# Loading the experts' w2 from ScalarE's own DMA queue instead of the sync engine's

**Profile.** The page is one execution under the profiler, slowest core; times in us unless marked ns, Lnnn a source line. Parts: engine busy times, 40 slices in busy tenths (PEclk is TensorE's granted clock), DMA queues, the critical chain, the costliest instruction groups (busy, mean ns, idle before and its releaser), DMA issues. The chain is left out here.

```text
span 1772.8 us, 21734 instructions
## 1 busy us (share of the span) xinstructions
PE 1509.0 (85%) x7021; PEld 1139.5 (64%) x7021; DVE 1049.6 (59%) x1535; ACT 781.1 (44%) x1343; POOL 362.5 (20%) x415
## 2 busy tenths in 40 slices
PE   5997994899998869876999999957974699999981
PEld 4796654799998758643766766723662566766750
DVE  4551892477776733243677777639345677677654
ACT  4234852355655741123655555512122355555530
POOL 2000001211211000111333443411010233443430
PEclk9998996999999989997999999976997799999995
DMA  5000003101000040266699999938032499999957
GB/s 194 30 21 0 1 1 94 37 1 36 1 1 1 1 190 1 100 278 232 246 364 356 361 356 350 358 136 356 1 121 109 173 357 350 357 367 362 353 210 290
DMA packets 87617, 316.95 MB, mean 179 GB/s; under 512 B 23105, under 2 KB 41195, under 8 KB 60408
## 3 DMA queue, kind: packets, MB, share of 16 engines
q1 hardware_dynamic: 64793, 265.65, 39.6%
q0 software_dynamic: 19296, 33.60, 5.0%
q10 hardware_dynamic: 3456, 16.78, 2.3%
HBM read 298.13 MB, written 54.53 MB: 199 GB/s over the span
## 5 line engine op out<-in xcount | busy, mean ns | idle before, releaser
L88 DVE TENSOR_TENSOR w_lo_e<-w_raw,w_hi_e 128x2048 fp32r<-128x2048 f32 x128 | 292.5, 2293 | 105.5 <-ACT w_hi_e L1690 105.4
L1690 ACT ACTIVATE w_hi_e<-w_raw 128x2048 fp32r<-128x2048 f32 x124 | 237.3, 1921 | 59.2 <-DMA w_raw<-in_expert_w 58.2
L1653 PE MATMUL ps<-w,hiddenT_e 128*128 128x512 f32 x512 | 235.9, 604 | 8.5 <-DVE hiddenT_e L1737 8.5
L1673 PE MATMUL ps<-w_hi_e,xT_hi_e 128*128 128x512 f32 x512 | 206.6, 404 | 0.0
L1673 PE MATMUL ps<-w_hi_e,xT_lo_e 128*128 128x512 f32 x512 | 200.7, 392 | 0.0
L1673 PE MATMUL ps<-w_lo_e,xT_hi_e 128*128 128x512 f32 x512 | 200.3, 391 | 0.0
L1653 PEld LDWEIGHTS ps<-w,hiddenT_e 128*128 128x128 f32 x512 | 98.8, 193 | 109.0 <-issue 104.2
L88 DVE TENSOR_TENSOR xT_lo_e<-ps,xT_hi_e 128x512 fp32r<-128x512 f32 x132 | 85.1, 686 | 87.5 <-ACT xT_hi_e L1696 87.5
L1598 POOL DMA_INDIRECT y_rows<-y_block_e,scatter_rows x64 | 64.9, 1014 | 351.0 <-DVE y_block_e L1742 316.6
L1701 ACT ACTIVATE y_block_e<-ps 128x512 f32<-128x512 f32 x64 | 38.2, 598 | 194.5 <-PE ps L1653 194.5
L888 PE MATMUL ps<-w_qkv_hi,hT_mix_hi 128*128 128x384 f32 x256 | 91.8, 359 | 26.8 <-DVE w_qkv_lo L88 26.8
(11 more groups left out here) (327 smaller groups left out, 2908.2 us busy)
## 6 DMA issues: line engine op xcount, KB each, us to landing
w_raw<-in_expert_w SPq DMA_DIRECT2D x128, 1024.0 KB, 14.0
w<-in_expert_w SPq DMA_DIRECT2D x64, 1024.0 KB, 8.8
h_rows<-h_ffn SPq DMA_DIRECT2D x16, 512.0 KB, 15.1
y_by_token_mix<-y_rows SPq DMA_DIRECT2D x8, 1024.0 KB, 12.4
w_fourier_dft<-fourier_rows SPq DMA_DIRECT2D x4, 2048.0 KB, 25.1
y_by_token<-y_rows ACTq DMA_DIRECT2D x8, 1024.0 KB, 10.1
w_qkv_raw<-in_w_in SPq DMA_DIRECT2D x12, 512.0 KB, 5.4
w_ssd_raw<-in_w_in SPq DMA_DIRECT2D x5, 1024.0 KB, 5.6
```

The costliest lines, as they stand in the source:

```text
L88: return e.tensor_tensor(out=out, in0=a, in1=b, op=op)
L1653: last = nc.tensor.matmul(g.ps[:, 5 + half, :], hT[:, j, :], w2s[:, s, j, half * HALF:(half + 1) * HALF], start=j == 0, stop=j == 1)
L1673: last = nc.tensor.matmul(g.ps[:, s, :], a[:, s, j, :], b[s][:, :, j, :], start=j == 0 and n == 0, stop=j == KT - 1 and n == 2)
L1690: nc.scalar.activation(wh[s][:, n, :, :], raw[:, s, n, :, :], ACT.Copy).then_inc(whr, 1)
```

**Old kernel.**

- time, median of 3: 1773.66 us (1772.59 to 1774.59)
- the profiled execution: its time, its span: 1774.64 us, 1772.8 us
- TensorE busy in the span: 1509.0 us, 85%
- VectorE, ScalarE, GpSimd busy: 1049.6, 781.1, 362.5 us
- expert stages, by w2's down matmuls: the first and the second lie within 856.9 to 1731.6 us together
- TensorE, VectorE, ScalarE, GpSimd busy in 1500 to 1600 us: 99.54, 71.18, 55.20, 40.18 us
- granted clock, DMA share, rate in 1500 to 1600 us: 1.00, 0.93, 360 GB/s
- w1 and w3 (`w_raw`): 128 loads of 1 MB: 14.0 us from issue to landing
- w2 (`w`): 64 loads of 1 MB: 8.8 us from issue to landing

**Task.**

```python
def expert_dispatch(xf, expert_idx, gates, w1, w3, w2):
    # the 2 x 1024 assignments, sorted by expert and padded to blocks of 128 rows
    ...
    def run_block(args):
        xblk, e = args                                    # 128 x 1024
        hid = jax.nn.silu(xblk @ w1[e]) * (xblk @ w3[e])  # 128 x 256
        return hid @ w2[e]                                # 128 x 1024
    yb = lax.map(run_block, (xb, block_expert)).reshape(p_rows, d)
    ...
```

**Modification.** The sync engine's program keeps w1 and w3 only. ScalarE issues w2 of block k + 1 on its own DMA queue, at the end of its step k, behind its copy of y of block k - 1. The condition on `yr` is the same. For the blocks whose expert is known only at run time, ScalarE reads the expert's number itself. `load_w2` is unchanged.

```diff
@@ sync engine
-            def down_w(k, s, m):
-                x = expert_of(k, m)
-                wait(sp, yr, k - 1)
-                load_w2(sp, e, x, s)
-
             def step(i, s, m):
 
                 k = 2 * i + s
-                if s == 0:
-                    for_next(sp, i, m, lambda: w13(k + 2, s, m))
-                    down_w(k + 1, 1 - s, m)
-                else:
-                    for_next(sp, i, m, lambda: (w13(k + 2, s, m), down_w(k + 1, 1 - s, m)))
+                for_next(sp, i, m, lambda: w13(k + 2, s, m))
 
             sp.wait_ge(e.routed, 1)
             pairs(sp, step)
@@ ScalarE
                 nc.scalar.activation(sg[:, s, :], g.ps[:, s, 0:HID], ACT.Silu).then_inc(sil, 1)
                 if not (isinstance(k, int) and k == 0):
                     copy_y(k - 1, 1 - s, 16 * (i - 1 + s))
-
+                if s == 0:
+                    down_w(k + 1, 1 - s, m)
+                else:
+                    for_next(act, i, m, lambda: down_w(k + 1, 1 - s, m))
+
+            def down_w(k, s, m):
+                x = k if m is None else act.value_load(g.block_expert[0:1, bass.ds(k, 1)], min_val=0, max_val=EXPERTS - 1)
+                wait(act, yr, k - 1)
+                load_w2(act, e, x, s)
+
+            act.wait_ge(e.routed, 1)
             pairs(act, step, lambda m: copy_y(2 * m + 1, 1, 16 * m))
```

**Outcome.** Faster: a run takes 0.80% less time than it did.

The changed kernel takes 1758.82 us (median of 4, 1758.23 to 1762.17) against 1773.74 us (median of 4). The ratio is 0.9920, 95% interval 0.9903 to 0.9937: 14.9 us or 0.8% faster. The profiled execution of the changed kernel is the slowest of its four (1762.17 us, span 1760.4 us); its first copy of y comes 2.1 us later than in the kernel before (862.9 against 860.8 us). In another execution of the same kernel, of 1756.8 us, it comes at 857.4 us, so the 2.1 us are no effect of the change.

A forecast was written before the change was run, and what follows sets the result against it. It took TensorE and the DMA both to run nearly full in the 64 expert-stage blocks. Of at best 64 x 0.24 = 15 us it took half, 7 us, with ScalarE's added issue mostly hidden: 1767 us, range 1757 to 1777.

The forecast's parts named there:

- The path: In the 64 expert-stage blocks, TensorE waits 0.24 us each for the hidden tile, late through w3's load, rounding and split.
- The earlier issue: On the sync engine, w1 goes out about 4 us sooner and w3 about 1 to 2 us sooner.
- The size: Over 64 expert blocks, at best 15 us goes; half taken, 7 us, as part of the lateness may be rate.
- the upper bound: In the expert stages, the whole 0.24 us of each block goes: 64 x 0.24 = 15 us.
- The room to fill: While the sync engine waited, the DMA engines fell to a share of 0.58, so there is room for earlier loads.
- ScalarE's extra issue: One w2 issue per block after the copy of y, 0.33 us, perhaps 0.5 us with address arithmetic, mostly hidden.
- The strongest other side: w2's second queue takes bandwidth from w1 and w3, its issue delays ScalarE's splits: 0.15 us more per block, 1783 us; slower 0.13.

**Why the kernel became faster, and what the prediction had right and wrong.**

The main cause: before, TensorE stood waiting for the hidden tile in many blocks, because w1 and w3 of that block had landed late; a block took 10.26 us on average where TensorE's own work takes 10.02 us. After the change no block waits for a load in mid-stage, and all but the third (10.10 us) and the last of each stage take 10.01 to 10.03 us. Two things make the weights land in time, and with all the bytes loaded the whole gain needs both. The table has the time of each combination as a ratio to the kernel before.

| what issues w2, and when w1 and w3 go out | ratio | interval |
|---|---|---|
| sync engine, w2 ahead of w1 and w3, both behind the wait for the down matmuls (before) | 1 | |
| ScalarE, the wait kept in the sync engine | 1.0026 | 1.0012 to 1.0041 |
| sync engine, w2 behind w1 and w3, the wait kept | 0.9974 | 0.9961 to 0.9987 |
| sync engine, w2 behind w1 and w3, no wait ahead of them | 0.9949 | 0.9929 to 0.9969 |
| ScalarE, no wait ahead of w1 and w3 (the change) | 0.9920 | 0.9903 to 0.9937 |

The first is the earlier issue: the sync engine no longer waits for the down matmuls before it issues the next w1 and w3. With that wait put back into the changed kernel it took 1777.5 us against 1758.8. The second is that the loads then keep up. On the sync engine's queue alone the same early issue gave 1764.5 us: landing times of w1 and w3 grew from 9.9 to 15.3 us over some twelve blocks, and from the 18th block of the second stage on TensorE waited again, now for w2, which landed 16.6 us after its issue, while with w2 on ScalarE's queue w1 and w3 stayed near 12.0 us and w2 at 10.1 us. When only half of each w2 was loaded, the single queue kept up too, at 1758.7 us, which shows that the bytes, and not the order or w2's late issue, were what was left. With the late issue kept and w2 loaded for the first two blocks only, a third fewer weight bytes, the kernel took 1758.8 us as well: a later issue does no harm where there are fewer bytes to move.

Point by point:

- **The path.** The prediction put the stall on a chain from the load of w3 over ScalarE's rounding and VectorE's split to the hidden tile, and priced it by the mean block against the quickest, 0.24 us each. Right: 64 x 0.24 = 15 us, and 14.9 us came back, 14.0 us of it found in the two expert stages of the profiles. From 1450 to 1690 us in the trace of the changed kernel nobody waits for the hidden tile, where TensorE's weight loads had waited 6.7 us.
- **The earlier issue.** It said that w1 would go out about 4 us sooner and w3 1 to 2 us sooner. Against the copy of y they go out 4.2 and 2.7 us sooner. The direction was right, and w3 came out better than said.
- **The size, where the prediction was off.** It took half of the 15 us, 7 us, as part of the lateness might be rate that an earlier issue can't mend. The doubt was sound: earlier issue on one queue left about 6 us of the 15 (1764.5 against 1758.8 us). What was missed is that the second queue removes that part. The measured term is 14.9 us and not 7; the time, 1758.8 us, lies near the low end of the range of 1757 to 1777 us and 8 us under the 1767 us. Half was a choice between two bounds, with no measurement behind it; that the upper bound came true whole is more than the reasoning had earned.
- **The room to fill.** It argued from one microsecond in which the mean DMA share was 0.58 while the sync engine waited. The sync engine had waited since 1497 us, and in the three microseconds before that one the share was 1.06, 1.01 and 0.97. Such a dip is still there after the change (0.61 in 1507 to 1508 us); from 1450 to 1650 us the share rose only from 0.93 to 0.96. One low microsecond was weak evidence, and a mean over 16 engines may hide that they don't finish together, as told below.
- **ScalarE's extra issue.** It was put at 0.33 to 0.5 us and mostly hidden. Measured 0.34 us, and ScalarE's next work still waits 0.44 us for TensorE: it costs nothing.
- **The strongest other side.** It feared that w2 on a second queue takes bandwidth from w1 and w3 when they are wanted, for 1783 us. This does happen where all three go out at one moment: with the wait kept, w1 and w3 landed after 15.2 us instead of 14.1, and the kernel took 1777.5 us. In the change w2 shares the DMA with them just as much, as it is issued every 10.02 us and takes 10.1 us to land; but w1 and w3 go out 4.2 and 2.7 us sooner and land after 12.0 us, which is in time.

**What to carry to other kernels.**

In an in-order issuing engine, look for a wait that stands ahead of loads that don't need it; move the load that needs it behind them or to another engine, and look at the landing times over many iterations: here a lead of some microseconds hid for seventeen blocks that one queue didn't keep up. Where busy shares of TensorE and the DMA are both above 0.9, price a stall by the average iteration less the quickest; here that gave 15 us, and the gain was 14.9 us. Don't add a queue without also moving the issue: done alone it made this kernel 0.26% slower.

**What the runs showed of the hardware.**

- A load raises its semaphore 16 times, and the 16 increments don't come together. From the landings kept in the traces (1420 to 1700 us; medians of each of the four semaphores of w1 and w3), in us before the last increment:

| | 9th of 16 | 12th | 15th |
|---|---|---|---|
| before | 3.0 to 4.0 | 0.7 to 1.2 | 0.1 |
| the change | 2.4 to 5.3 | 0.7 to 0.8 | 0.1 to 0.2 |
| w2 loaded for the first two blocks only | 0.2 to 0.4 | 0.1 to 0.2 | 0.0 to 0.1 |

  A load's consumer waits for the last one. Read as shares of the 16 engines, which is an inference, more than half of them had done their part 3 us before the slowest at full load, so a mean share of 0.93 need not mean spare room on the slowest. The spread alone is not the stall: it is as wide in the changed kernel, which doesn't stall.
- From 1450 to 1650 us one queue with the early issue moved 362 GB/s and two queues 367 GB/s, both at a DMA share of 0.96 (a second profile of the two queues: 367 GB/s at 0.97).
- The kernel before moved 360 GB/s in the same stretch at a share of 0.93, with its landing time steady at 14.1 us. Its 10.26 us for a block against 10.02 us is 2.4% more, and 367 against 360 GB/s is 2% more: its pace and its rate went together, though the trace showed the stall as a wait for a single tile.
